# Gate matrices of the V stage: four groups in one run every eight tiles, in place of two groups every four tiles

### What does this kernel compute?

```python
def peer_ffn(x, w_q, sub_keys, u_tab, v_tab):
    ...
    expert = (i1 * PEER_NKEYS + i2).reshape(B, S, PEER_HEADS * PEER_TOPK)
    gates = jax.nn.softmax(best_s, axis=-1).reshape(B, S, PEER_HEADS * PEER_TOPK).astype(x.dtype)
    ...
    def chunk_fn(args):
        x_c, e_c, g_c = args
        u = u_tab[e_c]
        h = jax.nn.gelu(jnp.einsum('bcd,bced->bce', x_c, u), approximate=False)
        return jnp.einsum('bce,bced->bcd', g_c * h, v_tab[e_c])
```

### What does the change do?

From turn 2 to turn 13 of V, PE multiplies the gates of four groups in one run at the start of each second turn, into the four banks `ring_banks`, and no gates in the turn between. Two more sets of tables are placed: one in the room of `xt_half`, one partly there and partly over blocks 6 and 7 of h, so DVE's wait before turn 1 is for `wlo_done` of 8 in place of 6. In turn 1 DVE makes the tables of all four groups of the first run, in place of two. In the double turns DVE applies one group and makes one group's tables for the next run in every two tiles, as before. ACT gets one wait ahead of the first squares of the last V tiles. Turns 0, 1, 14 and 15 keep their pattern on PE.

```diff
-TABLE_BLOCKS = 6
+TABLE_BLOCKS, QUAD_BLOCKS = 6, 8
+QUAD, QUAD_TURNS = 4, (2, 14)
...
-                      (tables_1, gate_tables("_2v", act)))
+                      (tables_1, gate_tables("_2v", act),
+                       (place("onehots_3v", [P, GROUP, 3 * SEG], f16, at=xt_at + 8192),
+                        place("gated_3v", [P, PARTS, GROUP, SEG], f16, at=xt_at + 11264)),
+                       (place("onehots_4v", [P, GROUP, 3 * SEG], f16, at=xt_at + 13312),
+                        place("gated_4v", [P, PARTS, GROUP, SEG], f16,
+                              at=act + TABLE_BLOCKS * SEQ * 4))))
...
                     g = i - (V_TURN - V_AHEAD)
+                    if g == 0 and j == 0:
+                        act.wait_ge(*g_ps(layer, GROUPS + TURN_GROUPS * QUAD_TURNS[1]))
...
-                def gate_block(seg, i, k):
+                def gate_block(seg, i, k, banks=2):
...
-                    src = (acc_banks, ring_banks)[seg][k % 2][:, :]
+                    src = (acc_banks, ring_banks)[seg][k % banks][:, :]
...
                 turn_by_group(1, 0, [(1, 1, 0)], next_made=True)
-                dve.wait_ge(*wlo_done(layer, TABLE_BLOCKS))
-                turn_by_group(1, 1, [(1, 2, 0), (1, 2, 1)])
-                with dve.Fori(2, V_TURN - V_AHEAD) as i:
-                    turn_by_pair(1, i, ((1, i + 1, 0), (1, i + 1, 1)))
+                dve.wait_ge(*wlo_done(layer, QUAD_BLOCKS))
+                first, last = QUAD_TURNS
+                turn_by_group(1, 1, [(1, first, k) for k in range(QUAD)])
+
+                def quad_turns(i, following):
+
+                    for k in range(QUAD):
+                        gate_block(1, i, k, QUAD)
+                        after = following[k]
+                        if after:
+                            one_hots(*after, k)
+                        for j in range(GROUP_TILES):
+                            rest_beside(1, i, GROUP_TILES * k + j)
+                            if after and j == 0:
+                                gated(*after, k)
+
+                with dve.Fori(first // 2, last // 2 - 1) as double:
+                    quad_turns(2 * double, [(1, 2 * double + 2, k) for k in range(QUAD)])
+                quad_turns(last - 2, [(1, last, 0), (1, last, 1), None, None])
...
-                def gate_matrices(seg, i, k, slot=0):
+                def gate_matrices(seg, i, k, slot=0, banks=2):
...
-                    pe.wait_ge(*w_done(layer, seg * GROUPS + TURN_GROUPS * i + (k - 1)))
+                    before = k - 1 if banks == 2 else 0
+                    pe.wait_ge(*w_done(layer, seg * GROUPS + TURN_GROUPS * i + before))
                     for t in range(GROUP):
-                        dst = (acc_banks, ring_banks)[seg][k % 2][:, t * SEG:(t + 1) * SEG]
+                        dst = (acc_banks, ring_banks)[seg][k % banks][:, t * SEG:(t + 1) * SEG]
...
-                with pe.Fori(2, V_TURN - V_AHEAD) as i:
-                    v_turn(i, gates=2)
+                with pe.Fori(QUAD_TURNS[0] // 2, QUAD_TURNS[1] // 2) as double:
+                    for k in range(QUAD):
+                        gate_matrices(1, 2 * double, k, k, QUAD)
+                    v_turn(2 * double, gates=0)
+                    v_turn(2 * double + 1, gates=0)
```

### What did one profiled run look like?

One profiled execution on the slowest core, in us unless ns is written; L12 is line 12 of the kernel. 1 busy time (PEld: TensorE's weight loads), 2 busy tenths in 40 slices (PEclk: granted clock), 3 DMA queues, 4 the chain that ended last, 5 costly groups with the idle time before them and its releaser, 6 DMA issues.

```text
span 1768.4 us, 37837 instructions
## 1 busy us (share of the span) xinstructions
PE 1753.0 (99%) x14024; PEld 1377.9 (78%) x14024; DVE 1470.9 (83%) x2636; ACT 1327.9 (75%) x1777; POOL 455.4 (26%) x643
## 2 busy tenths in 40 slices
PE   8999999999999999999999999999999999999998
PEld 8779888999988888544487898889999888884443
DVE  8878988788878888787898799897777788877887
ACT  4689999888874445888746899998888644468885
POOL 0010001122223333555400100111222233335553
PEclk9999999999999999999999999999999999999999
DMA  8556665655545566666274666656555355757661
GB/s 258 154 206 199 196 201 181 201 188 180 183 130 187 169 233 240 221 200 207 87 214 143 215 200 199 198 189 192 178 189 184 128 178 177 258 200 244 197 208 37
DMA packets 96005, 333.52 MB, mean 189 GB/s; under 512 B 11680, under 2 KB 16032, under 8 KB 95648
## 3 DMA queue, kind: packets, MB, share of 16 engines
q1 hardware_dynamic: 88992, 317.51, 55.0%
q10 hardware_dynamic: 6912, 14.77, 2.8%
HBM read 328.20 MB, written 4.03 MB: 188 GB/s over the span
## 4 chain that ended last, share of the span: by engine, by line
PE 93%; DVE 4%; ACT 2%; issue 1%; POOL 0%; DVEq 0%; ACTq 0%; POOLq 0%
PE bank L1819 14%; PE bank L1820 13%; PE bank L1821 13%; PE bank L1870 9%; PE bank L1872 9%; PE bank L1871 9%; PE bank L1886 6%; PE bank L1890 6%; PE bank L1888 6%; PE bank L2148 3%; DVE half_tiles L1134 1%; PE bank L1958 1%; PE bank L2105 1%; ACT squares_unread L712 1%; DVE matched_keys L1581 0%
## 5 line engine op out<-in xcount | busy, mean ns | idle before, releaser
L1819 PE MATMUL bank<-xt_half,half_tiles 128*128 128x256 f16 x2272 | 618.9, 272 | 2.3 <-DVE half_tiles L1134 1.3
L1821 PE MATMUL bank<-xt_half,half_tiles 128*128 128x256 f16 x2272 | 619.1, 273 | 0.0
L1820 PE MATMUL bank<-xt_half,half_tiles 128*128 128x256 f16 x2272 | 619.0, 272 | 0.0
L1134 DVE SCALAR_TENSOR_TENSOR half_tiles<-raw,to_half,half_tiles 128x1024 f16<-128x1024 f32 x280 | 357.7, 1278 | 88.6 <-ACT half_tiles L704 87.3
L694 ACT ACTIVATE hi<-raw 128x1024 fp32r<-128x1024 f32 x184 | 194.6, 1060 | 238.2 <-PE bank L1872 199.4
L704 ACT ACTIVATE half_tiles<-raw,to_half 128x1024 f16<-128x1024 f32 x280 | 319.2, 1140 | 6.6 <-POOL to_half L610 6.3
L712 ACT ACTIVATE squares_unread<-raw 128x2048 bf16<-128x2048 f32 x140 | 266.2, 1902 | 0.7 <-DMA raw<-in_stream 0.6
L1819 PEld LDWEIGHTS bank<-xt_half,half_tiles 128*128 128x128 f16 x2272 | 222.2, 98 | 28.6 <-issue 2.8
L1117 DVE TENSOR_TENSOR lo<-raw,hi 128x1024 fp32r<-128x1024 f32 x184 | 240.4, 1309 | 4.5 <-ACT hi L694 3.2
L1821 PEld LDWEIGHTS bank<-xt_half,half_tiles 128*128 128x128 f16 x2272 | 222.1, 98 | 25.8
L1820 PEld LDWEIGHTS bank<-xt_half,half_tiles 128*128 128x128 f16 x2272 | 222.0, 98 | 24.2
(11 more groups left out here) (257 smaller groups left out, 2779.8 us busy)
## 6 DMA issues: line engine op xcount, KB each, us to landing
raw<-in_stream SPq DMA_DIRECT2D x464, 512.0 KB, 4.0
v_raw<-in_stream SPq DMA_DIRECT2D x128, 512.0 KB, 4.3
early_raw<-in_stream SPq DMA_DIRECT2D x8, 512.0 KB, 5.8
shifted_u<-x_kept ACTq DMA_DIRECT2D x16, 142.0 KB, 5.2
ln_g<-in_ln_p ACTq DMA_DIRECT2D x4, 512.0 KB, 5.6
ln_b<-in_ln_p ACTq DMA_DIRECT2D x4, 512.0 KB, 7.1
keys_sb<-in_keys_t ACTq DMA_DIRECT2D x2, 1024.0 KB, 6.9
x_kept<-x ACTq DMA_DIRECT2D x4, 512.0 KB, 4.1
```

Of the source, the lines that this page charges most:

```text
L1134: vec.scalar_tensor_tensor(here[:, 1, :], raw_of(f), to_half[:, slot:slot + 1], here[:, 0, :], ALU.mult, ALU.subtract)\
L1819: mm(dst, weight(0, slot, k), xt[:, k, 0, :], start=k == 0, stop=False)
L1820: mm(dst, weight(0, slot, k), xt[:, k, 1, :], start=False, stop=False)
L1821: last = mm(dst, weight(1, slot, k), xt[:, k, 0, :], start=False, stop=k == KC - 1)
```

### How fast was the old version?

| | |
|---|---|
| time, median of 3 runs | 1770.62 us (1769.98 to 1770.65) |
| the profiled execution's own time | 1770.35 us |
| its span in the profile | 1768.4 us |
| PE busy | 1753.0 us, 99% of the span |
| DVE busy | 1470.9 us, 83% |
| ACT busy | 1327.9 us, 75% |
| POOL busy | 455.4 us, 26% |
| chain of waits that ended last | PE 93%, DVE 4%, ACT 2%, issue 1% |
| matmuls of gate matrices (L2148), busy | 44.3 + 18.9 + 17.7 us |

### What did the forecast say?

PE was taken to bound the kernel, with DVE ahead by about 2 us per turn. Losses of 5.5 to 7.5 us per layer, 12.7 us in both, less 1.3 saved, gave 1782.0 us, between 1776.5 and 1786.0.

### What happened to the run time?

Slower: a run takes 0.72% more time than it did.

| | before | after |
|---|---|---|
| time, median of 6 | 1770.38 us (1769.98 to 1770.92) | 1782.75 us (1782.37 to 1785.53) |
| ratio | | 1.0072, 95% interval 1.0062 to 1.0082: slower |
| profiled execution, its span | 1770.35, 1768.4 us | 1782.73, 1780.6 us |
| PE busy | 1753.0 us | 1754.0 us |
| POOL busy | 455.4 us | 496.2 us |

A forecast was written before the change was run, and what follows sets the result against it.

The forecast's parts named there:

- The saving: Gate runs on PE: six fewer per layer, twelve in all, each costing some 0.1 us, save about 1.3 us.
- The stall in turn 1: Turn 1 of V: DVE waits for POOL's eighth low part, so PE gets its table late and idles 4.1 us per layer.
- The four tables in one burst: Before the first run of four: DVE makes four tables instead of two, adding 1.5 to 3.5 us of idle PE.
- Later double turns keep DVE ahead.: After the first run of four: DVE stays ahead of PE, with no further loss, but lost PE time is not regained.

### Why was the prediction right, and where it was incomplete?

The prediction was 1782.0 us, the time 1782.75, 12.4 us above the 1770.38 before. The main cause is the one it named: DVE waits, ahead of turn 1 of V (a turn is four tiles), for eight low parts of the weights (which POOL makes) instead of six, since the fourth set of tables lies over two more blocks of h. DVE stood idle 6.17 us there in each layer, and PE behind it 3.56 us. With the old pattern of pairs and only this wait raised from six to eight, the kernel took 1781.08 us, 11.0 us more than the kernel before beside it (1770.10); with the change whole and only this wait moved to the instruction that needs it, 1775.65 us, 7.1 us less than the change.

- **The saving.** The prediction took about 1.3 us for twelve runs fewer, from a first wide matmul that holds the next up 0.31 instead of 0.23 us. Two turns with one run of four take 23.76 us, with two runs of two 23.91: 0.15 us each, 1.8 us in twelve. Right, a little small.
- **The stall in turn 1.** 4.1 us of idle PE per layer were forecast; 3.7 us were lost. Right.
- **The four tables in one burst.** 1.5 to 3.5 us per layer were forecast, from 3 to 4 us more of DVE between the gate block and the last table; in the first layer 1.3 were lost, in the second none, since PE ran slowly there and the tables came in time. The term was too large: DVE needed 7.75 us there in place of 5.92, 1.8 more, because two of its instructions were lengthened before (1.50 and 1.23 us) and none after (0.95 and 0.68). Taken by itself the burst is dearer: with the wait moved out of the way its late tables cost 2.5 us per layer, and with most of three of its eight table instructions left out as well the kernel went from 1775.65 to 1771.37 us. The prediction added stall and burst as if each cost in full. They overlap: behind the stall the late tables cost 1.3 and 0 us in the two layers, not 2.5 in each, though the low parts then came later (2.4 and 2.2 us lost against 1.4 per layer with the wait moved). So the parts measured alone, 11.0 us for the wait and 5.5 for all the rest of the change, make 16.5, not 12.4; that the clock fell in both layers with the wait alone and in one with the whole change is part of this difference, some 2.5 us.
- **"Later double turns keep DVE ahead."** The prediction took the first run of four as the last place of loss. This step failed in the first double turn, the eight tiles from that run on. POOL's low parts came late there and cost 2.4 and 2.2 us in the two layers. DVE, behind in its work, runs in the first layer from 542.23 to 568.13 us without an idle moment, and POOL's instruction, 1.13 us on average between 550 and 580 us before, takes 2.58 there. With DVE made to pause for 2 us until POOL had caught up, PE no longer waited for POOL, and POOL's mean between 552 and 572 us fell from 3.29 to 1.35 us. So DVE's work held POOL up. Why it did so there, and not beside a DVE just as busy after the pause (0.97 us on average), stays open. From the second double turn on the step held: two turns took 23.76 us, and PE worked without a gap.
- **The clock.** The prediction had no term for it. Behind the stall of the second layer matmuls started every 0.43 instead of 0.23 us for 3.65 us, at a granted clock of 0.83 over 10 us, which cost 1.6 us. Behind the same stall of the first layer the clock stayed at 1.00; it fell in neither layer of the kernel before.

So the mechanism was right in its main part, and that the sum came within 1 us is luck: two terms were missing and the term for the tables was too large. Against 12.7 us forecast as lost the starts show 15.0 (7.5 the stall, 1.3 late tables, 4.6 late low parts, 1.6 the clock), less 1.8 saved. That leaves 13.2, close to the 13.1 us by which V grew from turn 1 to turn 14 in the two layers; the span grew by 12.2.

### What carries over to other kernels?

When buffers are laid over something that comes free late, put the wait at the one instruction that needs the room: an engine that works in program order holds up all behind it, and here one constant (six to eight) cost 11.0 us where the change could save 1.8. Moving the wait alone did not make the change pay (1775.65 us). Extra work for a first round, here two more tables in one burst, falls on an engine with little slack and reaches the bound engine even if the steady state has room. To spread it over turns is the obvious next step; it was not tried. And an engine that has fallen behind can hold up others that were never late before: look for their waits before taking the rest as unchanged.

### What did the runs show of the hardware?

- POOL's subtraction of 128x256 elements, 1.13 us on average between 550 and 580 us of the kernel before, took 5.46, 4.43, 4.43 and 3.30 us in a row from 551.20 us on in the changed kernel. DVE had no idle moment beside these up to 568.13 us, and its instructions kept their lengths (0.68, 0.95 and 1.21 us) in that stretch. A DVE without idle moments is not enough for this: it was busy for all 14 us from 558 to 572 us of the kernel with the pause, and the subtraction took 0.97 us there. In other stretches it is DVE's instruction that is lengthened (0.68 to 1.22, 1.21 to 1.76 us). The Trainium skill, page "SBUF — State Buffer", section "Who interferes with whom", says that a DVE instruction with two inputs in SBUF and a GpSimd instruction that reads SBUF exclude each other, whichever issues first holding the ports for its whole length. The trace agrees that one of the two waits, and in the slow stretch POOL got in only at a gate block, which reads PSUM, or when DVE fell idle. It shows more than a wait for one instruction: a low part whose input ACT had made by 559.84 us let PE start only at 565.50, and no DVE instruction between lasts over 1.23 us. Why POOL gets in between two instructions of DVE in some stretches and not in others was not tried.
- After 3.56 us without work PE resumed, and about a microsecond later its matmuls started at half pace for some 3.7 us, in the second layer of the changed kernel but not in the first; the granted clock over those 10 us is 0.83, a mix of the levels of 2.4 and 1.2 GHz. With the wait alone and with the pause the same stall was followed by the lower clock in both layers (0.66 to 0.83 over the same 10 us). With PE idle 1.66 and then 0.50 us at the same place, in the kernel with the wait moved to its use, it stayed at 1.00. The times of the runs that have the stall spread more (1782.37 to 1785.53 us, before 1769.98 to 1770.92), and with the wait alone the shortest, 1779.27 us, had a mean granted clock of 0.999, the longest, 1782.39 us, one of 0.996.
